# A two-block diffusion and attention network on one core: the first four feature tiles are shifted and multiplied before the last modulation group has passed through PE

**Profiler page.** One profiled execution on the slowest core, in us unless ns is written; L12 is line 12 of the kernel. 1 busy time (PEld: TensorE's weight loads), 2 busy tenths in 40 slices (PEclk: granted clock), 3 DMA queues, 4 the chain that ended last, 5 costly groups with the idle time before them and its releaser, 6 DMA issues.

```text
span 2612.3 us, 43890 instructions
## 1 busy us (share of the span) xinstructions
PE 2554.1 (98%) x16510; PEld 2281.6 (87%) x16510; DVE 1849.2 (71%) x2823; ACT 1123.9 (43%) x1747; POOL 372.6 (14%) x359
## 2 busy tenths in 40 slices
PE   7999999999999999999999999999999999999998
PEld 4888888779888888888887999988999998899998
DVE  5899985566868678687366655676577787657776
ACT  3222233444222243222244544655656565565655
POOL 2101010231101021010111100300031130002111
PEclk8999999999999999999999999999999999999999
DMA  9566653134555535555232466544556654455664
GB/s 294 172 194 193 194 178 92 57 93 126 159 163 159 163 116 164 164 158 162 84 111 79 131 186 184 148 142 124 154 170 189 183 162 145 117 161 176 181 183 121
DMA packets 653993, 400.53 MB, mean 153 GB/s; under 512 B 12007, under 2 KB 614724, under 8 KB 653698
## 3 DMA queue, kind: packets, MB, share of 16 engines
q1 hardware_dynamic: 651232, 394.15, 50.2%
q0 software_dynamic: 2048, 3.48, 0.9%
q10 hardware_dynamic: 546, 0.61, 0.1%
HBM read 397.14 MB, written 1.05 MB: 152 GB/s over the span
## 4 chain that ended last, share of the span: by engine, by line
PE 87%; DVE 7%; ACT 3%; issue 2%; SPq 1%; DMA 0%; POOL 0%; DVEq 0%; ACTq 0%; POOLq 0%
PE psum L2381 18%; PE psum L2382 18%; PE psum L2383 18%; PE psum L2503 4%; PE psum L2504 4%; PE psum L2505 4%; PE psum L2181 3%; PE psum L2183 3%; PE psum L2182 3%; DVE w_lo L1300 2%; PE psum L2347 2%; PE psum L2348 2%; PE psum L2349 2%; PE psum L2596 1%; PE psum L2555 1%
## 5 line engine op out<-in xcount | busy, mean ns | idle before, releaser
L1300 DVE TENSOR_TENSOR w_lo<-raw,w_hi 128x1024 fp32r<-128x1024 f32 x609 | 764.9, 1256 | 343.7 <-ACT w_hi L923 341.6
L923 ACT ACTIVATE w_hi<-raw 128x1024 fp32r<-128x1024 f32 x609 | 639.5, 1053 | 402.0 <-PE psum L2383 252.2
L2381 PE MATMUL psum<-H_hi,w_hi 128*128 128x256 f32 (+1 forms) x2128 | 715.5, 336 | 6.0 <-issue 2.5
L2382 PE MATMUL psum<-H_hi,w_lo 128*128 128x256 f32 (+1 forms) x2128 | 714.1, 336 | 0.0
L2383 PE MATMUL psum<-H_lo,w_hi 128*128 128x256 f32 (+1 forms) x2128 | 714.0, 336 | 0.0
L2381 PEld LDWEIGHTS psum<-H_hi,w_hi 128*128 128x128 f32 x2128 | 404.7, 190 | 48.7 <-POOL H_lo L2090 3.1
L2383 PEld LDWEIGHTS psum<-H_lo,w_hi 128*128 128x128 f32 x2128 | 404.9, 190 | 40.7
L2382 PEld LDWEIGHTS psum<-H_hi,w_lo 128*128 128x128 f32 x2128 | 404.9, 190 | 40.3
L2030 POOL TENSOR_TENSOR G_lo<-g,G_hi 128x512 f32 (+3 forms) x132 | 149.8, 1135 | 1351.8 <-ACT G_hi L1049 1059.7
L1353 DVE SCALAR_TENSOR_TENSOR quad_acc<-quad_ring,c_pad,quad_acc 128x512 f32<-128x512 f32 x448 | 338.3, 813 | 0.8
L2503 PE MATMUL psum<-H_hi,w_hi 128*128 128x256 f32 (+1 forms) x960 | 299.3, 312 | 3.3 <-ACT U L1199 2.4
(11 more groups left out here) (265 smaller groups left out, 3938.9 us busy)
## 6 DMA issues: line engine op xcount, KB each, us to landing
raw<-ffn_w_in SPq DMA_DIRECT2D x176, 512.0 KB, 4.7
raw<-w_in SPq DMA_DIRECT2D x148, 512.0 KB, 3.8
quad_ring<-w_mod SPq DMA_DIRECT2D x66, 1024.0 KB, 5.2
raw<-w_up SPq DMA_DIRECT2D x88, 512.0 KB, 3.9
raw<-ffn_w_out SPq DMA_DIRECT2D x64, 512.0 KB, 4.5
raw<-w_out SPq DMA_DIRECT2D x32, 512.0 KB, 3.6
raw<-w_down SPq DMA_DIRECT2D x32, 512.0 KB, 4.0
raw<-ffn_w_out SPq DMA_DIRECT2D x32, 384.0 KB, 3.3
```

Of the source, the lines that this page charges most:

```text
L923: act.activation(w_hi[:, slot, :], raw[:, slot, :], ACT.Copy).then_inc(hi_done, 1)
L1300: dve.tensor_tensor(w_lo[:, slot, :], raw[:, slot, :], w_hi[:, slot, :].bitcast(F32), ALU.subtract).then_inc(lo_done, 1)
L2381: pe.matmul(o, wh, xh[:, k, 0:width], start=k == 0, stop=False)
L2382: pe.matmul(o, wl, xh[:, k, 0:width], start=False, stop=False)
```

**Old kernel.**

- median of 3 runs: 2611.77 us (2611.7 to 2612.19)
- the profiled execution: 2614.18 us
- its span: 2612.3 us, 43890 instructions
- PE busy: 2554.1 us, 98% of the span
- DVE busy: 1849.2 us, 71%
- ACT busy: 1123.9 us, 43%
- mean granted clock: 0.994 of full speed

**Task.**

```python
m  = (silu(c)     @ w_mod[l] + b_mod[l]).reshape(B, 9, D)
mc = (silu(c_ctx) @ w_mod[l] + b_mod[l]).reshape(1, 9, D)
def rms_norm(x, g):      return x * rsqrt(mean(x * x) + 1e-6) * g
def mod_norm(x, m, i, g): return rms_norm(x, g) * (1 + m[:, 3 * i + 1]) + m[:, 3 * i]
def swiglu(h, w1, w2):
    a, b = split(h @ w1, 2)
    return (silu(a) * b) @ w2
x = x + 0.5 * m[:, 3 * i + 2] * swiglu(mod_norm(x, m, i, g), w1, w2)     # i = 0 first
```

**Modification.** PE no longer does the fourth quad ahead of the first product. It does feature tile k = 0 of units 0 and 1, then the sixteen matmuls of the fourth quad, then k = 1 and 2, then the four transposes of that quad, then k = 3 to 7. DVE adds the shift's bias in two parts, tiles 0 to 3 (`first_shift`) and 4 to 7 (`mod_ready`), and its order is rewritten so that the first part comes after the sums of quad 2. ACT waits for `first_shift` ahead of k = 0 and for `mod_ready` ahead of k = 4, and `w_hi` of unit 2 moves from behind k = 1 to behind k = 4. No computation, load or buffer is added or removed, but for one more pair of small bias additions and one semaphore.

```diff
--- before.py
+++ after.py
@@ -301,6 +301,7 @@
     quad_moved = sem("quad_moved")
     quad_summed = sem("quad_summed")
     mod_ready = sem("mod_ready")
+    first_shift = sem("first_shift")
     mod_step = sem("mod_step")
 
     silu_done = sem("silu_done")
@@ -1146,14 +1147,16 @@
             if nm["kind"] == "first":
                 first_split(0)
                 first_split(1)
-                act.wait_ge(mod_ready, 1)
+                act.wait_ge(first_shift, 1)
                 for k in range(KD):
+                    if k == 4:
+                        act.wait_ge(mod_ready, 1)
                     act.wait_ge(n_mul, nm["a0"] + k + 1)
                     for s in range(2):
                         ins = act.activation(H_hi[:, k, s * S:s * S + S], T1[:, k, s * S:s * S + S], ACT.Identity,
                                              bias=modv[:, 0, 0, k, s:s + 1])
                     ins.then_inc(h_hi_done, 1)
-                    if k == 1:
+                    if k == 4:
                         first_split(2)
             elif nm["kind"] == "mod":
                 seg = nm["seg"]
@@ -1407,34 +1410,56 @@
             quad_sums(1, FIRST_QUADS[1])
             first_scale()
             dve.wait_ge(rstd_spread, 1)
-            for k in range(KD):
-                if k == 4:
-                    quad_to_rows(2)
-                if k == 6:
-                    quad_sums(2, FIRST_QUADS[2])
+
+            def scaled(k):
                 for s in range(2):
                     cols = slice(s * S, s * S + S)
                     ins = dve.scalar_tensor_tensor(T1[:, k, cols], X[:, k, cols], modv[:, 0, 1, k, s:s + 1], STAT[:, cols],
                                                    ALU.mult, ALU.mult)
                 ins.then_inc(n_mul, 1)
-            first_split(0)
-            quad_to_rows(3)
-            first_split(1)
-            quad_sums(3, FIRST_QUADS[3])
-            dve.wait_ge(quad_summed, 4)
-            for s in range(2):
-                ins = dve.tensor_tensor(modv[:, 0, 0, :, s], modv[:, 0, 0, :, s], vec("b_mod", 0, KD), ALU.add)
-            ins.then_inc(mod_ready, 1)
-            dve.wait_ge(mod_ready, 1)
-            for k in range(KD):
+
+            def shift(half, done):
+                cols = slice(4 * half, 4 * half + 4)
+                for s in range(2):
+                    ins = dve.tensor_tensor(modv[:, 0, 0, cols, s], modv[:, 0, 0, cols, s], vec("b_mod", 4 * half, 4), ALU.add)
+                ins.then_inc(done, 1)
+                dve.wait_ge(done, 1)
+
+            def low(k):
                 dve.wait_ge(h_hi_done, k + 1)
                 for s in range(2):
                     cols = slice(s * S, s * S + S)
                     ins = dve.scalar_tensor_tensor(H_lo[:, k, cols], T1[:, k, cols], modv[:, 0, 0, k, s:s + 1],
                                                    H_hi[:, k, cols].bitcast(F32), ALU.add, ALU.subtract)
                 ins.then_inc(h_lo_done, 1)
-                if k == 2:
-                    first_split(2)
+
+            scaled(0)
+            scaled(1)
+            quad_to_rows(2)
+            scaled(2)
+            quad_sums(2, FIRST_QUADS[2])
+            dve.wait_ge(quad_summed, 3)
+            shift(0, first_shift)
+            scaled(3)
+            first_split(0)
+            low(0)
+            first_split(1)
+            low(1)
+            scaled(4)
+            scaled(5)
+            low(2)
+            scaled(6)
+            quad_to_rows(3)
+            low(3)
+            scaled(7)
+            quad_sums(3, FIRST_QUADS[3])
+            dve.wait_ge(quad_summed, 4)
+            shift(1, mod_ready)
+            low(4)
+            low(5)
+            first_split(2)
+            low(6)
+            low(7)
 
         def dve_mod(seg, part):
             layer, i = seg // 3, seg % 3
@@ -2160,13 +2185,10 @@
         def pe_quads():
             pe.wait_ge(c_ready, 1)
             pe.wait_ge(init_copy, n_row_tiles + 8)
-            for q in range(START_QUADS):
-                if q < 3:
-                    for half in range(2):
-                        pe.wait_ge(quad_first_in[q][half], 16)
-                        pe_quad(q, half, quad_first[q][:, 4 * half:4 * half + 4, :])
-                else:
-                    pe_ring_quad(q)
+            for q in range(START_QUADS - 1):
+                for half in range(2):
+                    pe.wait_ge(quad_first_in[q][half], 16)
+                    pe_quad(q, half, quad_first[q][:, 4 * half:4 * half + 4, :])
                 pe_quad_turn(q)
 
         spread_read = []
@@ -2340,6 +2362,11 @@
                             at_least(pe, acc_free, ph.start - (1 if m == "merged" else 0))
                             order = [(v, k) for k in range(kk) for v in range(joint)]
                         for v, k in order:
+                            if ph.start == 0 and v == 0:
+                                if k == 1:
+                                    pe_ring_quad(START_QUADS - 1)
+                                if k == 3:
+                                    pe_quad_turn(START_QUADS - 1)
                             if v == 0:
                                 pe.wait_ge(*moving_wait(ph, k))
                             wh, wl = (w[:, (b + v) % 4, k * P:k * P + P] for w in (w_hi, w_lo))
```

**Outcome.** Change in run time: +0.20%.

The changed kernel takes 2619.22 us, median of 12 runs (2616.32 to 2620.08); the kernel before took 2612.07 us in 12 runs beside it (2611.7 to 2615.32). The ratio is 1.0020, with an interval of 1.0013 to 1.0028: slower by 5.2 us (3.4 to 7.3). The two medians by themselves are 7.2 us apart. The same kernel timed a second time gave 1.0019 (1.0010 to 1.0028), with medians of 2618.78 and 2613.11 us, 5.7 apart. So it is slower, by just about the 0.2% that was taken as the bound. The profiled execution took 2619.81 us, its span is 2618.0 us against 2612.3.

What follows compares the result with a forecast made beforehand. PE was taken as the bound, with the change acting only in the opening. Terms -0.9 + 2.4 + 0.66 + 2.2 = +4.4 us, taken as +4.2, gave a median of 2616.0 us, range 2613.6 to 2618.4.

Steps and rivals of the forecast that it cites:

- The bound: PE bounds the kernel from the first units on; the change acts only in the opening, so unit 2's start counts.
- The new start: First product in the opening, set by unit 1's raw weights, at 41.3 us: a gain of 0.9 us.
- The quad in the product: Fourth quad's sixteen matmuls between k = 0 and k = 1, partly at half clock: +2.4 us, bounds 1.92 and 3.87.
- The transposes: Fourth quad's transposes between k = 2 and k = 3, with DVE's copy covered: cost 0.66 us.
- The waits: PE stalls ahead of k = 4, 5 and 6 of 1.2, 0.4 and 0.6 us: sum 2.2, bounds 1.2 and 3.
- The sum: All terms up to unit 2's start: +4.4 us, or +3.9 with an earlier clock rise; +4.2 taken, unit 2 at 58.8.
- The time: Whole kernel: median from 2611.77 to 2616.0 us, +0.16%; profiled execution 2618.4 us.
- rival 1: Opening: clock rises late or falls in the new stalls, or quad wholly at half clock; over 5.2 us slower; chance 0.27.
- Rival 3: Opening: unit 1's raw weights land much earlier than 37.20 us, making it faster by more than 0.2%; chance 0.04.
- Rival 4: Behind the opening: the 4 us are given back where PE waits for something timed by itself; 2611.8 us; chance 0.03.
- The signs of being wrong: First matmul before 40 or after 42.2 us, half clock beyond 46 us, or unit 2's shift not the end's.

Runs made afterwards that it cites:

- The filled run: Changed kernel with 68 more unused matmuls between the transposes of quad 2 and the first product; 2623.11 us, ratio 1.0035.
- Turn early: Changed kernel with the fourth quad's four transposes between k = 1 and k = 2 instead of k = 2 and k = 3; 2616.89 us, ratio 1.0017.
- splits early: Changed kernel with both splits of unit 2 (`w_hi` on ACT, `w_lo` on DVE) moved into idle time; 2617.84 us, ratio 1.0016.
- raw 1 first: Changed kernel with unit 1's raw weights issued ahead of the two halves of the fourth quad's weights; 2613.40 us, ratio 1.0000.
- quads first: Kernel before with only the shift divided in two parts; PE does all four quads ahead of the first product; 2614.02 us, ratio 1.0003.

**Why the prediction was right, point by point.**

- **The bound.** Right up to the mark: the opening alone sets the shift, and unit 2's shift is carried unchanged for 1300 us. Behind it 1.3 us were added.
- **The new start.** Right in its mechanism, -1.8 instead of -0.9. By the steps of the prediction PE starts 4.1 us after the landing of `raw` 1; it was 3.95, 3.95, 3.96, 3.96, 3.96 in the five runs with this order and the old queue. The landing was 0.7 us earlier than in the rows of before, and varies from 35.95 to 38.10 over the profiles with that queue.
- **The quad in the product.** The term was mis-sized: 2.4 taken, 3.3 measured, since the clock rose 5.9 us after the first product instead of the 3 to 3.9 that I let it vary over. The upper bound of 3.87 held it. By the rule of the Trainium skill (TensorE: Matmul & The Clock Gate, section on the HAM clock gate) the moment isn't tied to the first matmul; the two profiles of before agree, 3 us after it in the one and 5.7 in the other. The filled run shows that it is the clock: 1.85 us when it is full.
- **The transposes.** 0.66 taken, 0.36 of delay measured (49.48 to 49.84): in the middle of the product the next matmul starts before their length in the row is over.
- **The waits.** 1.2, 0.4 and 0.6 taken, 2.2 in sum. Measured by the starts of the tiles: k = 3 to k = 4 2.72 us instead of 1.36, k = 4 to 5 1.68, k = 5 to 6 1.92, k = 6 to 7 1.50, so 1.4, 0.3, 0.6 and 0.1, 2.4 in sum. Turn early takes away the first, splits early the others: causes shown.
- **The sum.** -1.8, +0.2 for k = 0, +3.3, +0.4, +2.4: +4.5, against 4.42 measured and 4.2 taken. Two terms were off by 0.9 each, in opposite directions: that the sum came within 0.3 us is in part luck, the landing's above all.
- **The time.** 2616.0 was forecast, 2618.4 the top of the range; the ratio gives 2617.0, while the median by itself, 2619.2 against 2612.07 beside it, lies above that top. Of the 5.7 us of the span the 1.3 that are missing to the sum are not in the opening. They are the rest behind the mark, +1.3, in both profiles of the changed kernel, and there the half clock at 1685 us. I had no term for it; rival 1 looked for such a fall only in the opening.
- **The rivals.** Rival 1 by the quad wholly at half clock came near (3.3 of 3.87). Rival 3, that an early landing would turn it round, was set at 4.2 us; raw 1 first moved the landing by 5.1 us and turned +4.4 into -1.4. Rival 4 was wrong for this kernel: nothing was given back.
- **The signs of being wrong.** Of the three, two came true: the clock was at half until 46.3 us and not 46, and unit 2's shift (4.4) was not the shift of the end (5.7 in the span). The first is the mis-sized quad, the second the half clock at 1685 us. The first product (40.44 us) stood inside its bounds of 40 and 42.2.

**What stays open.** All kernels but the one before have one wait of about 2.3 us near 1680 us where that one has two; 10 of these 12 profiles have the fall of the clock behind it. The rows show how. DVE and POOL work side by side here, and of two instructions of theirs that start together the later is stretched: a `w_lo` of DVE that starts 0.04 us behind a sum of squares on POOL takes 2.33 us (1674.45 us before, 1681.48 in the changed kernel), one that starts 0.02 us ahead of such a sum takes 1.21, and the sum 2.34 instead of 1.3 (1678.91 and 1678.93 us, changed). The stretched `w_lo` is the sixth of this stretch before and the seventh in the changed kernel. The first row that differs is ACT's, which waits 0.45 us for POOL's first sum in both profiles of before and 0.72 to 0.74 in all twelve others. Why it does, with the same code there and the same distance up to the mark, I can't say. That the fall comes from the longer wait is argued, not shown. Whether less filling would gain wasn't tried. Nor was the moved DMA of raw 1 first on the kernel before, or on quads first, without the new order of PE; so what the new order is worth once the landing is early stays open.

**What to carry to other kernels.**

Work that an engine does while it waits is free; moved behind the start to make the start earlier, it costs its full price, and on PE while its clock is at half 1.8 times that (3.3 us for a quad that takes 1.85). Before the order of the engines is changed, look for what lands last: here one DMA moved ahead of two others was worth 5.8 us (5.0 of it the landing), and the new order without it lost 4.4. Where a kernel's runs differ by 3 to 6 us among themselves, compare the start of one fixed instruction just behind the change, and not the span.

**What the runs showed of the hardware.**

The same program has its half-clock stretches in other places from one execution to the next (before: rise at 45.2 or 48.4 us in the opening, a fall near 471 us or none), and these two cost 1.3 and 1.45 us. The spread of the kernel before, 2610.8 to 2617.8 us, goes with the clock: of its 87 executions beside the experiments the 11 with a mean granted clock of 0.993 took 2615.2 to 2617.8 us, the 16 with 0.996 took 2610.8 to 2613.3. And a float32 matmul with 32 stationary columns and 512 moving, once in the code, stands twice in the trace and takes the time of both, 0.22 us for the pair at full clock (14.80 us for 68, issued in turn to four groups of columns). Third, DVE beside POOL: of a `w_lo` and a sum of squares that start within 0.04 us of each other the first keeps its length (1.21 and 1.3 us) and the second takes 2.33 or 2.34 us.
